# A hybrid encoder trunk: order of the routing, and where an expert's extra rows are transposed

**Trace summary.** The page is one execution under the profiler, slowest core; times in us unless marked ns, Lnnn a source line. Parts: engine busy times, 40 slices in busy tenths (PEclk is TensorE's granted clock), DMA queues, the critical chain, the costliest instruction groups (busy, mean ns, idle before and its releaser), DMA issues.

```text
span 1609.0 us, 22137 instructions
## 1 busy us (share of the span) xinstructions
PE 1485.0 (92%) x7738; PEld 1126.8 (70%) x7739; DVE 1040.4 (65%) x1607; ACT 859.5 (53%) x1378; POOL 43.4 (3%) x46
## 2 busy tenths in 40 slices
PE   6999899999999999979995998999999999998990
PEld 3677577888878888866554666776678788886760
DVE  3577646455565455566525775776779898897773
ACT  2455515344444334355523666665677777776652
POOL 1000000000000000000001000001000001000000
PEclk9999999999999999989985999999999999999995
DMA  6200234645355541110023766666689898896654
GB/s 246 79 0 1 86 150 157 222 174 190 132 210 185 207 165 62 53 57 1 1 85 150 294 255 257 254 235 275 256 338 424 344 411 363 352 423 263 254 196 185
DMA packets 54936, 321.36 MB, mean 200 GB/s; under 512 B 7776, under 2 KB 8672, under 8 KB 21088
## 3 DMA queue, kind: packets, MB, share of 16 engines
q1 hardware_dynamic: 50128, 307.54, 48.9%
q0 software_dynamic: 4752, 13.11, 2.2%
HBM read 312.24 MB, written 12.58 MB: 202 GB/s over the span
## 4 chain that ended last, share of the span: by engine, by line
PE 83%; DVE 6%; ACT 4%; DMA 3%; issue 3%; ACTq 0%; SPq 0%; DVEq 0%; POOL 0%; POOLq 0%
PE PS L550 21%; PE PS L552 20%; PE PS L551 20%; PE PS L875 4%; PE PS L755 3%; PE PS L728 2%; DMA raw_gu<-in_moe_gu 2%; PE PS L565 2%; PE PS L637 2%; PE PS L699 2%; PE PS L859 1%; DVE lo_gu L1345 1%; ACT hi_gu L979 1%; PE PS L896 1%; PE PS L842 1%
## 5 line engine op out<-in xcount | busy, mean ns | idle before, releaser
L1345 DVE TENSOR_TENSOR lo_gu<-raw_gu,hi_gu 128x1024 fp32r<-128x1024 f32 x348 | 405.9, 1220 | 82.1 <-ACT hi_gu L979 81.0
L979 ACT ACTIVATE hi_gu<-raw_gu 128x1024 fp32r<-128x1024 f32 x348 | 342.8, 1054 | 38.0 <-DMA raw_gu<-in_moe_gu 30.0
L550 PE MATMUL PS<-hi_gu,xT_hi 128*128 128x512 f32 x864 | 349.0, 404 | 5.3 <-DVE xT_lo L1345 5.3
L551 PE MATMUL PS<-lo_gu,xT_hi 128*128 128x512 f32 x864 | 340.3, 394 | 0.0
L552 PE MATMUL PS<-hi_gu,xT_lo 128*128 128x512 f32 x864 | 340.1, 394 | 0.0
L1345 DVE TENSOR_TENSOR lo_down<-raw_down,hi_down 128x1024 fp32r<-128x1024 f32 x172 | 205.3, 1220 | 86.2 <-ACT hi_down L979 86.1
L550 PEld LDWEIGHTS PS<-hi_gu,xT_hi 128*128 128x128 f32 x864 | 164.7, 191 | 39.3 <-DVE xT_lo L1345 6.3
L552 PEld LDWEIGHTS PS<-hi_gu,xT_lo 128*128 128x128 f32 x864 | 164.3, 190 | 36.1
L551 PEld LDWEIGHTS PS<-lo_gu,xT_hi 128*128 128x128 f32 x864 | 164.7, 191 | 32.2
L979 ACT ACTIVATE hi_down<-raw_down 128x1024 fp32r<-128x1024 f32 x172 | 174.7, 1050 | 1.7 <-DMA raw_down<-in_moe_down 1.0
L550 PE MATMUL PS<-hi_down,hT_hi 128*128 128x512 f32 x432 | 172.5, 399 | 2.6 <-DVE hT_lo L1345 2.6
(11 more groups left out here) (240 smaller groups left out, 1812.8 us busy)
## 6 DMA issues: line engine op xcount, KB each, us to landing
raw_gu<-in_moe_gu SPq DMA_DIRECT2D x130, 1024.0 KB, 7.5
raw_down<-in_moe_down SPq DMA_DIRECT2D x64, 1024.0 KB, 7.8
raw_gu<-in_ffn_gu SPq DMA_DIRECT2D x44, 1024.0 KB, 5.0
raw_down<-in_ffn_down SPq DMA_DIRECT2D x22, 1024.0 KB, 4.8
w_qkv<-in_swa_w_qkv SPq DMA_DIRECT2D x6, 1024.0 KB, 8.5
swa_wo<-in_swa_w_o SPq DMA_DIRECT2D x2, 2048.0 KB, 7.8
y<-expert_rows SPq DMA_DIRECT2D x4, 1024.0 KB, 9.3
mla_wo<-in_mla_w_o SPq DMA_DIRECT2D x1, 3072.0 KB, 10.7
```

Of the source, the lines that this page charges most:

```text
L550: pe.matmul(dst, xh, wh, start=start, stop=False)
L551: pe.matmul(dst, xh, wl, start=False, stop=False)
L979: return act.activation(dst, src, ACT.Copy)
L1345: return tt(dst, src, hi.bitcast(F32), ALU.subtract)
```

**Starting point.**

| what | value |
|---|---|
| median of three runs | 1606.94 us (1605.46 to 1612.57) |
| the profiled execution, its own time | 1611.01 us |
| its span | 1609.0 us |
| busy PE / DVE / ACT / POOL | 1485.0 / 1040.4 / 859.5 / 43.4 us |
| granted PE clock, whole span | 0.962 |
| granted PE clock, 840 to 880 us / 1140 to 1400 us | 0.59 / 1.00 |
| share of PE in the chain that ended last | 83% |
| DMA share, 880 to 960 us / 1230 to 1320 us | 0.68 / 0.94 |

**Task.**

```python
def swiglu(h, w_gate, w_up, w_down):
    return (jax.nn.silu(h @ w_gate) * (h @ w_up)) @ w_down

def moe(h, router, w_gate, w_up, w_down):
    ...
    logits = (t @ router).astype(jnp.float32)
    top_val, top_idx = lax.top_k(logits, TOP_K)          # 2 of 8
    gates = jax.nn.softmax(top_val, axis=-1)
    combine = jnp.sum(jax.nn.one_hot(top_idx, N_EXPERTS) * gates[..., None], axis=1)
    for e in range(N_EXPERTS):
        y = y + combine[:, e:e + 1] * swiglu(t, w_gate[e], w_up[e], w_down[e])
    ...

# the whole: h = x; h += mla(norm(h)); h += swiglu(norm(h)); h += swa(norm(h)); h += moe(norm(h)); norm(h)
```

**Modification.**

- The copies of the extra rows go through two other PSUM banks (3 and 5). Their transposes are made behind the next expert's first gate and up products and ahead of the last down products, and for the first expert behind its first products. DVE copies them out behind the first hidden values. This is done for every expert, also one without extra rows.
- PE reads the next expert's row count into a register at the end of the expert before; GpSimd reads the largest count ahead of its loop.
- In the second step of an expert with extra rows, ACT and DVE split the first half of the next weights ahead of the step's own values and the second half behind them.
- In the routing, the third tile's rows are transposed between the two halves of the last output products, and the logits of three tiles follow them. The splits of the first expert's weights, the table load for Silu and the gates' arithmetic are placed elsewhere.
- The stores of an expert's results are released by halves.

The diff, without the semaphore's declaration:

```diff
@@ -293,6 +294,7 @@
 MOE_BANKS = (4, 5, 6, 1)
+FEW_BANKS = (3, 5)
@@ -334,10 +336,11 @@
         last = copy(GB[1 - t][:, half * 512:(half + 1) * 512], PS[:, 2 * t + half, :])
+    last.then_inc(yo_ready, 2 if kind == ONE else 1)
...
         last = copy(GB[0][0:FEW, j * FB:(j + 1) * FB], PS[FEW * j:FEW * (j + 1), 2, 0:FB])
-last.then_inc(yo_ready, 2)
+    last.then_inc(yo_ready, 1)
@@ -349,9 +352,13 @@
 MORE_THAN = (None, P + FEW, 3 * P)
-def later_turns(eng, turn_of):
-    most = eng.value_load(CNT[0:1, NE:NE + 1], min_val=0, max_val=CAP)
+def fullest(eng):
+    return eng.value_load(CNT[0:1, NE:NE + 1], min_val=0, max_val=CAP)
+def later_turns(eng, turn_of, most=None):
+    if most is None:
+        most = fullest(eng)
@@ -672,20 +679,23 @@
     last.then_inc(gu0_done, 1)
+def few_x(u):
+    pe.wait_ge(xlo_ev[1], u * 2)
+    unit_x(1, FEW_BANKS)
...
     four = shares(kind, 4)
-    if nt == 2 or few:
+    if nt == 2:
...
         unit_x(1)
-    else:
-        pe.sem_inc(xu_tr[1], 2)
@@ -770,8 +780,13 @@
     few_to_columns(s0 + (n - 1))
+if nt == 1:
+    pe.reg_load(rows_next, CNT[0:1, bass.ds(e + 1, 1)])
...
     first_gate_up(u + 1, s0 + n)
+    if nt == 1:
+        pe.wait_ge(xg_ready[1], e * 16 + 32)
+        few_x(u + 1)
@@ -917,12 +932,11 @@
 swa_out(NT - 1, 1, 0, 2)
+moe_x(2)
...
 pe.wait_ge(ld_route, 80)
-for t in range(2):
+for t in range(NT - 1):
     logits(t)
-moe_x(2)
-logits(2)
@@ -961,8 +975,12 @@
 first_gate_up(U_MOE, S_MOE)
+pe.wait_ge(xg_ready[1], 16)
+few_x(U_MOE)
+rows_next = pe.alloc_register("rows_next")
+pe.reg_load(rows_next, CNT[0:1, 0:1])
 with pe.Fori(0, NE) as e:
-    n = pe.value_load(CNT[0:1, bass.ds(e, 1)], min_val=0, max_val=CAP)
+    n = pe.snap(rows_next, min_val=0, max_val=CAP)
@@ -1104,9 +1122,9 @@
         copy(s_wh[c][:, k:k + 4, :], s_w[c][:, k:k + 4, :]).then_inc(sw_hi, 1)
-def hi_gu(s, par):
-    for i in range(2):
+def hi_gu(s, par, halves=(0, 1)):
+    for i in halves:
@@ -1128,7 +1146,8 @@
 def first_step(i, s):
-    hi_gu(s + 1, 1)
+    if not isinstance(i, int) or i:
+        hi_gu(s + 1, 1)
@@ -1155,12 +1174,13 @@
 ahead = chained and which == 0
+apart = few and which == 1
...
 elif nxt:
-    hi_gu(s + 1, 1 - par)
+    hi_gu(s + 1, 1 - par, (0,) if apart else (0, 1))
@@ -1179,6 +1199,8 @@
     return
+if apart:
+    hi_gu(s + 1, 1 - par, (1,))
@@ -1270,13 +1292,18 @@
 std(3, 2)
-for t in range(NT - 1):
+for t in range(2):
     x_evict(2, g_xT, t, MOE_BANKS)
+x_evict(2, g_xT, 2, MOE_BANKS)
...
 x_evict(2, g_xT, NT - 1, MOE_BANKS)
+hi_gu(S_MOE, 0)
...
 act.activation(g_e[:, :], g_d[:, :], ACT.Exp).then_inc(e_ready, 1)
-hi_gu(S_MOE, 0)
+act.wait_ge(lg_done, 1)
+hi_gu(S_MOE + 1, 1)
+act.wait_ge(e_ready, 1)
+act.activation(g_s1[:, 0:1], EPSC[:, :], ACT.Silu).then_inc(silu_set, 1)
@@ -1483,8 +1510,8 @@
                 s_xT[:, k, tok]).then_inc(sx_lo, 1)
-def lo_gu(s, par, before_last=None):
-    for i in range(2):
+def lo_gu(s, par, before_last=None, halves=(0, 1)):
+    for i in halves:
@@ -1508,14 +1535,33 @@
     lo_part(f_ld[par][:, 1, :], f_rd[par][:, 1, :], f_hd[par][:, 1, :]).then_inc(lo_d, 1)
-def first_step(i, s):
+def few_x(u):
+    dve.wait_ge(xu_tr[1], u * 2 + 2)
+    for hf in range(2):
+        dve.tensor_copy(f_xb[:, 4 * hf:4 * hf + 4, :],
+                        PS[:, FEW_BANKS[hf], :].rearrange("p (k q) -> p k q", k=4)[:, :, 0:FEW])\
+            .then_inc(xlo_ev[1], 1)
+def first_step(i, s, behind_hidden=None):
...
         tt(f_h[0][:, :], f_sg[0][:, :], PS[:, 4, FB:2 * FB], ALU.mult).then_inc(h0_ready, 1)
-    lo_gu(s + 1, 1, hidden)
-    lo_down(s, 0)
+        if behind_hidden:
+            behind_hidden()
+    if isinstance(i, int) and i == 0:
+        lo_gu(s + 1, 1, hidden, (1,))
+        lo_down(s, 0)
+        dve.wait_ge(silu_set, 1)
+        link(ts(g_s1[:, :], g_e[:, :], 1.0, None, ALU.add))
+        link(dve.reciprocal(G12[:, 0:NT], g_s1[:, :]))
+        tt(G12[:, NT:2 * NT], g_e[:, :], G12[:, 0:NT], ALU.mult)
+    else:
+        lo_gu(s + 1, 1, hidden)
+        lo_down(s, 0)
@@ -1525,14 +1571,6 @@
     unit_x_low(u, 1)
-elif few:
-    dve.wait_ge(xu_tr[1], u * 2 + 2)
-    for hf in range(2):
-        dve.tensor_copy(f_xb[:, 4 * hf:4 * hf + 4, :],
-                        PS[:, 6 + hf, :].rearrange("p (k q) -> p k q", k=4)[:, :, 0:FEW])\
-            .then_inc(xlo_ev[1], 1)
-else:
-    dve.sem_inc(xlo_ev[1], 2)
@@ -1549,12 +1587,13 @@
 ahead = chained and which == 0
+apart = few and which == 1
...
 elif nxt:
-    lo_gu(s + 1, 1 - par)
+    lo_gu(s + 1, 1 - par, halves=(0,) if apart else (0, 1))
@@ -1568,6 +1607,8 @@
         .then_inc(h_ready, 2 if ahead else 1)
+if apart:
+    lo_gu(s + 1, 1 - par, halves=(1,))
@@ -1777,11 +1818,7 @@
 tt(g_d[:, :], g_m2[:, :], g_m1[:, :], ALU.subtract).then_inc(d_ready, 1)
-dve.wait_ge(e_ready, 1)
-link(ts(g_s1[:, :], g_e[:, :], 1.0, None, ALU.add))
-link(dve.reciprocal(G12[:, 0:NT], g_s1[:, :]))
-link(tt(G12[:, NT:2 * NT], g_e[:, :], G12[:, 0:NT], ALU.mult))
+lo_gu(S_MOE, 0, halves=(0,))
@@ -1812,16 +1849,17 @@
 ts(LSG[:, :], LSM[:, :], 1, None, ALU.arith_shift_right).then_inc(lsg_ready, 1)
-lo_gu(S_MOE, 0)
+lo_gu(S_MOE, 0, halves=(1,))
+lo_gu(S_MOE + 1, 1, halves=(0,))
 unit_x_low(U_MOE, 0)
-first_step(0, S_MOE)
+first_step(0, S_MOE, lambda: few_x(U_MOE))
...
     with dve.If(e < NE - 1):
-        first_step(e + (NE * turn + 1), s0 + MOE_STEPS)
+        first_step(e + (NE * turn + 1), s0 + MOE_STEPS, (lambda: few_x(u + 1)) if kind[0] == 1 else None)
@@ -1892,8 +1930,8 @@
 e, turn = k % NE, k // NE
-pool.wait_ge(yo_ready, 2 * k + 4)
 for t in range(2):
+    pool.wait_ge(yo_ready, 2 * k + (3 + t))
@@ -1915,9 +1953,10 @@
         scatter(k)
+most = fullest(pool)
...
 experts(0)
-later_turns(pool, experts)
+later_turns(pool, experts, most)
```

More of the change, by code:

```diff
@@ L284, in build_trunk @@
         xg_ready = [sem(f"xg_ready{i}") for i in range(2)]
+        silu_set = sem("silu_set")
         gu0_done, sg0_done, h0_ready = sem("gu0_done"), sem("sg0_done"), sem("h0_ready")
```

**Outcome.** New time over old: 0.9953, so close to no change.

| | before | after |
|---|---|---|
| median of eight runs each | 1611.18 us (1605.46 to 1612.63) | 1601.69 us (1597.08 to 1603.79) |
| ratio after to before | | 0.9953, 95% interval 0.9936 to 0.9970 |
| span of the profiled execution | 1609.0 us | 1601.7 us |
| busy PE | 1485.0 us | 1485.3 us |
| granted PE clock, whole span | 0.962 | 0.965 |

The kernel is faster by about 7.5 us, not by 18.6: that is what the ratio gives, which the rest of this document goes by. (The two medians lie 9.5 us apart and the two spans 7.3; the forecast was made against a median of 1606.94.) Time is best compared in stages. The table takes the eight experts from the first transpose of each one's `rows_a` to that of the next, and, for those with extra rows, the second step from its first gate and up product to the third step's.

A forecast was written before the change was run, and what follows sets the result against it. TensorE was taken to bound the kernel (busy 92% of the span). Routing 4, expert 0 5, experts 1 and 2 8, expert 7 1.6, added transposes -4, second step 3, end 1: 18.6 us, so 1588 us, range 1579 to 1600.

The forecast's parts named there:

- Starts of expert 0, 1 and 7: At these experts' starts, extra rows' products wait less and, for 0 and 1, run warm: about 5, 4 and 1.6 us off.
- Start of expert 2: At expert 2's start, the same losses of issue, wait and cold products as expert 1: about 4 us off.
- Transposes for experts without extra rows: The four experts without extra rows now get their transposes too: 4 x 1.03 = 4 us more.
- Second step: In experts with extra rows, splitting weight work around the transposed values saves about half of 7.2 us of waits, 3 us.
- The rival that the prediction named: Second half of split makes third step's weights late, about 2.4 us in four experts: 1611 us; slower given 0.04.
- Routing: At the routing's end, the third tile ahead of the last output products lets more logits run warm: about 4 us off.
- End: At the kernel's end, stores issued by halves and the register loaded ahead on GpSimd save about 1 us.

**Why the forecast gain was more than twice the measured one.**

Forecast: 18.6 us, 1588 us, range 1579 to 1600. Measured: ratio 0.9953, about 7.5 us, 1601.69 us. The main cause: the second step of an expert with extra rows waited for the reload of a weight buffer, which the forecast had not looked at, and the change made that reload later; 3 us of gain were forecast for this step, and it and the step behind it lost 2.4. The end of the routing gave 3.8 us less than forecast and the start of expert 2 2.6 less. These three make 11.8 us; the other terms came out about 0.6 us better, and the two spans differ by 7.3 us. By stages of the two profiled executions:

- **Starts of expert 0, 1 and 7: right.** Their extra rows' products were forecast 5, 4 and 1.6 us earlier, because they would wait less for copies and for issue and run warm (at full clock); from the first step to the second it is 5.4, 3.9 and 1.6 us. Expert 0's own terms, a wait of 4.28 us and 1.71 us of cold products, add up to 6.0 and not 5; 0.58 us of the wait was left.
- **Start of expert 2: mis-sized.** It was priced like expert 1's, at 4 us. But before the change it had lost only 0.61 us of issue (1086.98) where expert 1 had lost 1.83, and its clock had not fallen: 1.93 us for the products. It gave 1.4.
- **Transposes for experts without extra rows: right.** Forecast 4 x 1.03 us of added work; experts 3 to 6 are 0.9 us longer each, 3.7 together.
- **Second step: failed, and this is the main cause.** It was said that splitting the weight work around the extra rows' values would save half of the 7.2 us of waits. Those waits did fall, to 1.1 us, but PE waits 7.9 us at the next gate and up products, and the second and third steps together got 2.4 us longer instead of 3 shorter. The step that failed was to price a wait by what ended it last (a copy on DVE) without asking when the weights could be there. The third step's weights reload the raw buffer that the first step's extra products read last. From the end of these products in expert 1 it takes 14.3 us until the weights are split (0.3 to the issue, 9.4 to the second half's landing, 2.0 to round it, 2.4 for the remainder, 0.2 between them), while PE has 12.0 us of work, as measured where the weights were in time. Before the change the weights were split after 12.6 us and the third step began after 14.0, so an earlier copy of the values could save at most 1.4 us here, and only if the weights came no later. They came later.
    - **Why later.** In expert 1, GpSimd's stores were issued 0.4 us ahead of the reload and 0.9 behind it, not 3.7 and 2.4 ahead, and the second half landed after 9.4 us, not 7.9. With the stores, and expert 1's gather of extra rows, held until the reload was in, it landed after at most 8.2 us, the second steps took 13.2 us, the low clock behind them was gone in all experts and the ratio was 0.9923.
    - **Expert 0.** Its second step grew from 13.1 to 15.4 us, which gives back nearly half of the early start. The reload now follows the gather of expert 1's extra rows by 2.6 us, not by 8.0. With the gather held, the step took 13.3 us. But with the gather as close and only the order of the splits put back, the reload's first half landed 1.8 us sooner than in the changed kernel, so how much the gather adds varies and is not settled.
    - **Reload and order apart.** In kernels whose first extra products read the second step's weights instead (they compute wrong values for those columns, in the same number of products), the reload need not wait for them; the first of these early loads was held until the first expert's rows were gathered. With the new order of the splits the second steps then took 13.1 us (ratio 0.9928), with the old order 11.9 us, like any other step (0.9893). So of each second step's excess over 11.9 us, 0.8 to 2.3 are the late reload, with 1.6 us of low clock behind it in three of four, and 1.2 are the new order, which starts ACT's second half 8.8 us behind the extra products even when the weights are there. With late weights the new order does help: with it alone undone the wait grew from 9.0 to 11.5 us and the ratio was 1.0010.
- **The rival that the prediction named** was that the new order makes the third step's weights late by 2.4 us in each of four experts. The wait did appear there, 2.0 us each, but taking the new order back made the kernel slower (1.0010), and with the weights in time the order costs 1.2 us, half of what the rival said. Its 1611 us does not follow from its terms either: 5 + 8 + 1.6 + 1 us of gain less 10 and 4 leave 1.6, that is 1605 us.
- **Routing: failed, 0.2 us for 4.** It was said that an earlier third tile lets more of the logits run warm. The fourth tile's rows were indeed ready at 836.0, against 838.7 before, but the third tile's logits now stand ahead of them in PE's order and run cold: in 7.58 us of products of 8 columns the granted clock falls from 0.87 in one stretch of 4 us to 0.50, that is 1.2 GHz, in the next, with PE busy throughout in the profile. 1.0 us was left at the end of the logits, and the read of a count into a register on GpSimd, ahead of the first gather, took that back; the forecast had seen this load only as a gain at the end. With it behind the loop the transposes followed the list after 5.68 us and not 6.80.
- **End: undecided.** The forecast's 1 us was met in the one pair of traces (46.3 and 45.2 us), but across all kernels with the change the stage behind the experts lies between 43.5 and 47.1 us.

The page "DMA: Bandwidth & Descriptors" of the Trainium skill says, under "Issuing engines are not separate DMA queues", that transfers started by sync, scalar and GpSimd run on the same 16 DMA engines and interleave. The runs agree: GpSimd's stores lengthened SP's reload (9.4 against at most 8.2 us), and SP's early loads lengthened GpSimd's gather, for which PE waited 11.9 us against 7.7.

Behind a wait of 2.04 us, expert 1's next step took 13.5 us, its granted clock 0.55 in the first 3.8 of them, where it took 12.0 with the stores held back and a wait of 1.05 us. The page "TensorE: Matmul & The Clock Gate" of the Trainium skill, under "HAM oscillation — how this bites in real kernels", describes waits for the next slice of weights that put PE back on the slow clock. The trace agrees in experts 1, 2 and 7 (waits of 2.04, 2.09 and 1.70 us), but in expert 0 a wait of 2.03 us was followed by a step of 11.9 us at a granted clock of 1.00. The length of the wait alone does not decide it; what does stays open.

**What to carry to other kernels.**

The profile puts a wait down to whoever releases it last; before it is priced, follow the second-latest releaser too, here a buffer's reload that begins with its last reader. When work is moved earlier, list the transfers that its end releases and what else is issued at that moment. And price repeated events one by one: the starts of two experts that look alike gained 3.9 and 1.4 us, because one had waited 1.2 us longer for issue and had run its products at a low clock.

**What the runs showed that was not expected.**

- Reading one count into a register on GpSimd delayed the next indirect transfer's issue by 0.72 us (1.64 against 0.92 behind the list) and went with a longer issue instruction (1.62 against 1.21 us).
- PE fell to half clock while the profile shows it busy without a gap: before the change 32 logits products of 8 columns took 3.63 us in a row, after it 48 took 7.58, with the granted clock at 1.00 in the first two microseconds and 0.50 from the fourth on.
- Two loads of 1 MB, issued 0.8 and 1.4 us behind one gather of 128 rows, lengthened PE's wait for it by 4.2 us.
